# A two-layer hybrid encoder on 8 cores: the feed-forward's norm and transposition moved to its neighbours, and loads moved at two borders

### What does this kernel compute?

```
def rmsnorm(x, g): y = x * rsqrt(mean(x*x) + EPS); return y * g
layer 0: mixer = gated delta rule (4 heads) and latent attention (4 heads), joined, @ w_out
layer 1: mixer = Griffin block: causal conv + RG-LRU scan, times a GeLU gate, @ w_out
x = x + rmsnorm(mixer(rmsnorm(x, g0)), g1)
x = x + rmsnorm(cross_attention(rmsnorm(x, g2), mem), g3)
def swiglu(h, w_in, w_out):
    gate, up = split(h @ w_in, 2)          # w_in 1024 x 5632
    return (silu(gate) * up) @ w_out       # w_out 2816 x 1024
x = x + rmsnorm(swiglu(rmsnorm(x, g4)), g5)
```

### Which lines change?

It has four parts.

1. **First half of the feed-forward.** `pre_*` is gone. Inside the output stage's steps 16 to 18 ACT and DVE sum the squares of tiles 0 to 7, DVE scales both gains (in buffers of their own) and writes the 8 normed tiles, and SP turns them by DMA into hT. POOL issues the first and second groups' wg and wu in step 16; wout alone waits for x of tile 15.
2. **Second half.** The squares of tiles 8 to 15 follow the first half's last `actT`; the tiles are normed between the down-projection's `tmp` instructions and turned by DMA. The first group's weights of the second half stay where they were on POOL.
3. **Border of delta rule and output stage, layer 0.** e_w_out is loaded by POOL ahead of block 12. SP issues the gains, the first two pieces of x and fVW before the last two turns of `outa`, and fA and the other six pieces behind them. To free the place, q, k and v change places in qkvT.
4. **Start.** x is loaded first, into four buffers; the first four tiles are normed before the rotary tables are computed; wqkv and wz wait until the fourth tile of x has landed; PE waits for all four turns.

The Griffin block and the end are as before, and so is layer 1's border into the output stage. The core of the diff:

```
+def ffn_load(k, l, f, half, g):
+    pool = k.pool
+    w_in = k.dram["ffn_w_in"][l].rearrange("(kc kp) n -> kp kc n", kp=128)
+    s = g % 2
+    if g >= 2:
+        pool.wait_ge("pu", l, half, 4 * (g - 2) + 3)
+    elif half == 1:
+        pool.wait_ge("pu", l, 0, 4 * (9 + g) + 3)
+    pool.dma(f["wg"][s][:, :, :], w_in[:, :, g * 256:(g + 1) * 256]).then_inc(k.landed("wg%d" % s, l, half, g), 16)
+    pool.dma(f["wu"][s][:, :, :], w_in[:, :, DFF + g * 256:DFF + (g + 1) * 256]).then_inc(
+        k.landed("wu%d" % s, l, half, g), 16)
...
     pool.wait_ge("x", prev, 15)
+    for q in range(2):
+        pool.dma(f["wout"][:, q * 11:(q + 1) * 11, :], w_out[:, q * 11:(q + 1) * 11, :]).then_inc(
+            k.landed("wout%d" % q, ("ffn", l)), 16)
     for half in range(2):
-        load(half, 0)
-        if half == 0:
-            for q in range(2):
-                pool.dma(f["wout"][:, q * 11:(q + 1) * 11, :], w_out[:, q * 11:(q + 1) * 11, :]).then_inc(
-                    k.landed("wout%d" % q, ("ffn", l)), 16)
-        for g in range(1, 11):
-            load(half, g)
+        for g in range(0 if half else 2, 11):
+            ffn_load(k, l, f, half, g)
...
+def ffn_turn(k, l, f, i):
+
     sp = k.sp
+    sp.wait_ge("h", ("ffn", l), i)
+    if i % 8 >= 2:
+        sp.wait_ge("fhT%d" % (i % 2), l, i - 2)
+    sp.dma_t(f["hT"][:, :, (i % 8) * 128:(i % 8 + 1) * 128], f["hb"][i % 2][:, :]).then_inc(
+        k.landed("fhT%d" % (i % 2), l, i), 16)
+
+
+def ffn_sp(k, l, f):
+    k.sp.wait_ge("pu", l, 0, 43)
+    for i in range(8, 16):
+        ffn_turn(k, l, f, i)
...
+def ffn_sq_dve(k, l, f, prev, half):
+
+    dve = k.dve
+    for t in range(half * 8 + 1, half * 8 + 8, 2):
+        dve.wait_ge("x", prev, t)
+        if t >= 3:
+            dve.wait_ge("ssd", ("ffn", l), t - 2)
+        if t == 9:
+            dve.wait_ge("fhT1", l, 7)
+        xt = k.x[:, t, :]
+        dve.stt(f["hb"][1][:, :], xt, 1.0, xt, ALU.mult, ALU.mult, accum_out=f["ss"][:, t:t + 1]).then_inc(
+            k.up("ssd", ("ffn", l), t))
+
+
+def ffn_h(k, l, f, t):
+    dve = k.dve
+    dve.wait_ge("ssd", ("ffn", l), t // 8 * 8 + 7)
+    dve.wait_ge("rs", ("ffn", l), t // 8)
+    if t >= 2:
+        dve.wait_ge("fhT%d" % (t % 2), l, t - 2)
+    dve.stt(f["hb"][t % 2][:, :], k.x[:, t, :], f["rs"][:, t:t + 1], f["gains"][0][:, :], ALU.mult,
+            ALU.mult).then_inc(k.up("h", ("ffn", l), t))
...
+    pe.wait_ge("cmt", l, 15)
+    pe.wait_ge("cE", l, 15)
     for half in range(2):
-        pre_pe(k, ("ffn", l, half), 8, f["pre"])
+        for i in (6, 7):
+            pe.wait_ge("fhT%d" % (i % 2), l, half * 8 + i)
...
-        gain_scale(k, f["gain"], ("ffn5", l, half))
+        if half == 0:
+            ffn_sq_dve(k, l, f, prev, 1)
+            ffn_h(k, l, f, 8)
         for i in range(8):
+            if half == 0 and i + 9 < 16:
+                ffn_h(k, l, f, i + 9)
...
+        if s == 16:
+            sp.wait_ge("cO", l, 15)
+            ffn_gains(k, l, k.ff)
+    for i in range(8):
+        ffn_turn(k, l, k.ff, i)
...
+        if s == 16:
+            pool.wait_ge("cO", l, 15)
+            ffn_load(k, l, k.ff, 0, 0)
+            ffn_load(k, l, k.ff, 0, 1)
...
+        if s == 16:
+            act.wait_ge("cO", l, 15)
+            ffn_sq_act(k, l, k.ff, ("xa", l), 0)
+        if s == 17:
+            ffn_rs_act(k, l, k.ff, 0)
...
+        if s == 16:
+            dve.wait_ge("cO", l, 15)
+            ffn_sq_dve(k, l, k.ff, ("xa", l), 0)
+            for i in range(2):
+                dve.wait_ge("gain", ("ffn", l, 1))
+                ins = dve.ts(k.ff["gains"][i][:, :], k.ff["gains"][i][:, :], 32.0, None, ALU.mult)
+            ins.then_inc(k.up("gains", ("ffn", l)))
+            dve.wait_ge("gains", ("ffn", l))
+        if s >= 17:
+            for t in range(4 * (s - 17), 4 * (s - 17) + 4):
+                ffn_h(k, l, k.ff, t)
...
+    def load(t):
+        b = l0_buf(t)
+        sp.dma(f["xs"][b][:, :], x_in[:, t, :]).then_inc(k.landed("xs%d" % b, t), 16)
+
+    for t in range(4):
+        load(t)
+    gain_load(k, f["gain"], "l0", dr["norm_gains"][0, 0, :])
     sp.dma(k.identf[:, :], dr["ident_f32"]).then_inc(k.landed("c_identf"), 16)
+    cols_sp(k, "norm", f["prown"], [dr["e_q_norm"][0:1, :], dr["e_kv_norm"][0:1, :]], None)
+    cols_sp(k, "conv", f["prowc"], [dr["e_conv_w"][0, j:j + 1, :] for j in range(4)], None)
     sp.dma(f["invf"][:, :], dr["inv_freq"]).then_inc(k.landed("c_invf"), 16)
     sp.dma(f["posi"][:, :], dr["positions"].partition_broadcast(128)).then_inc(k.landed("c_pos"), 16)
-    for t in range(2):
-        sp.dma(f["xs"][t][:, :], x_in[:, t, :]).then_inc(k.landed("xs%d" % t, t), 16)
-    gain_load(k, f["gain"], "l0", dr["norm_gains"][0, 0, :])
-    cols_sp(k, "norm", f["prown"], [dr["e_q_norm"][0:1, :], dr["e_kv_norm"][0:1, :]], None)
-    cols_sp(k, "conv", f["prowc"], [dr["e_conv_w"][0, j:j + 1, :] for j in range(4)], None)
+    sp.dma(f["ones"][:, :], dr["ones_bf"]).then_inc(k.landed("c_ones"), 16)
+    for t in range(16):
+        b = l0_buf(t)
+        sp.wait_ge("h", "l0", t)
+        if t >= 4:
+            sp.wait_ge("lhT%d" % b, l0_back(t))
+        sp.dma_t(f["hT"][:, :, 16 + t * 128:16 + (t + 1) * 128], f["hb"][b]).then_inc(
+            k.landed("lhT%d" % b, t), 16)
+        if t < 2:
+            load(t + 4)
+        elif 4 <= t < 14:
+            load(t + 2)
...
     pool.dma(f["wlat"][:, :, :], w_in[:, :, 2048:2632]).then_inc(k.landed("wlat"), 16)
+    pool.wait_ge("xs3", 3)
...
+    gain_scale(k, f["gain"], "l0")
     for t in range(4):
         h(t)
+    cols_dve(k, "norm", f["pcoln"], 2, 2, 0)
+    cols_dve(k, "conv", f["pcolc"], 4, 12, 1)
+    trig()
...
+        if p == 7:
+
+            sp.wait_ge("gK", 15)
+            sp.wait_ge("pqg", 15)
+            ca_gains(k, 0, k.ca)
+            gd_sp_x(k, 0)
+            ca_values_load(k, 0, k.ca)
+            gd_sp_x(k, 1)
     sp.wait_ge("gmx0", 14)
     sp.wait_ge("gmx1", 15)
-    x_in = dr["x"].rearrange("(t p) d -> p t d", p=128)
     sp.wait_ge("gPO", 15)
     sp.wait_ge("pgz", 15)
-    for q in range(8):
-        sp.dma(k.x[:, 2 * q:2 * q + 2, :], x_in[:, 2 * q:2 * q + 2, :]).then_inc(k.landed("xin%d" % q), 16)
+    ca_scores_load(k, 0, k.ca)
+    for q in range(2, 8):
+        gd_sp_x(k, q)
...
+        if i == 12:
+            ca_wout_load(k, 0, k.ca, k.dram["e_w_out"][0].rearrange("(kc kp) n -> kp kc n", kp=128))
```

More of the change, by code:

```diff
@@ L378, in ffn_map @@
     f = {}
-    f["gain"] = m("gain", [D], F32)
+    f["gains"] = [m("fg%d" % i, [D], F32) for i in range(2)]
+    f["hb"] = [m("hb%d" % i, [D], BF16) for i in range(2)]
+    f["junk"] = m("junk", [D], BF16)
+    f["tmp"] = [m("tmp%d" % i, [D], F32) for i in range(2)]
+    f["sg"] = [f["tmp"][0][:, 0:512], f["tmp"][0][:, 512:1024]]
+    f["wg"] = [m("wg0", [8, 256], BF16)]
+    f["wu"] = [m("wu0", [8, 256], BF16)]
+    for n in ("ss", "rs", "pss", "prs"):
+        f[n] = m(n, [16], F32)
+    f["hT"] = m("hT", [8, 1024], BF16)
@@ L504, in ffn_dve @@
                 n += 1
[L505 removed]
+        if half == 0:
+            ffn_sq_dve(k, l, f, prev, 1)
+            ffn_h(k, l, f, 8)
         for i in range(8):
+            if half == 0 and i + 9 < 16:
+                ffn_h(k, l, f, i + 9)
             if i < 2:
                 dve.wait_ge("gu", l, half, 43)
[L509 removed]
+            post_dve(k, ("ffn", l), half * 8 + i, k.bank(4 + (i % 2) * 2, 2), f["gains"][1], k.post)
 def ffn(k, l, prev):
[L513 removed]
+    f = k.ff
     ffn_pool(k, l, f, prev)
[L515 removed]
+    ffn_sp(k, l, f)
     ffn_pe(k, l, f, prev)
@@ L716, in ca_map @@
     f = {}
+    f["wout"] = m("wout", [8, D], BF16)
     f["gm"], f["gp"], f["gy"] = (m("g%d" % i, [D], F32) for i in range(3))
-    f["wout"] = m("wout", [8, D], BF16)
+    f["hb"] = [m("hb%d" % i, [D], BF16) for i in range(2)]
+    f["VW"] = m("fVW", [8, D], BF16)
     f["A"] = m("fA", [8, D], BF16)
-    f["VW"] = m("fVW", [8, D], BF16)
-    f["hb"] = [m("hb%d" % i, [D], BF16) for i in range(2)]
     f["hT"] = [m("xhT%d" % i, [8, 128], BF16) for i in range(3)]
@@ L732, in ca_map, with ca_gains, ca_scores_load, ca_values_load @@
     return f
+def ca_gains(k, l, f):
+    sp = k.sp
+    ng = k.dram["norm_gains"]
+    for t, row in ((f["gm"], 1), (f["gp"], 2), (f["gy"], 3)):
+        sp.dma(t[:, :], ng[l, row, :].partition_broadcast(128)).then_inc(k.landed("cg", l, row), 16)
+def ca_scores_load(k, l, f):
+    k.sp.wait_ge("fast", 2 * l + 1)
+    k.sp.dma(f["A"][:, :, :].rearrange("p c n -> p (c n)"), k.fa[l]).then_inc(k.landed("cA", l), 16)
+def ca_values_load(k, l, f):
+    k.sp.wait_ge("fvst", 2 * l + 1)
+    k.sp.dma(f["VW"][:, :, :].rearrange("p c n -> p (c n)"), k.fv[l]).then_inc(k.landed("cVW", l), 16)
+def ca_wout_load(k, l, f, w_o):
+    for q in range(2):
+        k.pool.dma(f["wout"][:, q * 4:(q + 1) * 4, :], w_o[:, q * 4:(q + 1) * 4, :]).then_inc(
+            k.landed("wout%d" % q, "ca", l), 16)
 def ca_sp(k, l, f, free):
     sp = k.sp
```

(21 more changed lines are left out.)

161 lines of the change are left out of this document (72 added, 89 removed).

### What does the profiler show before the change?

How to read it: one execution, slowest core, us unless ns; L and a number is a source line. 1 busy time by engine, 2 the same in 40 slices (tenths; PEclk the granted TensorE clock), 3 DMA queues, 4 the chain that set the end, 5 groups by cost and what they waited for, 6 DMA issues and landing times.

```text
span 3118.2 us, 32467 instructions; the slowest of 8 cores (3083.3 to 3118.2 us)
## 1 busy us (share of the span) xinstructions
PE 2156.3 (69%) x11165; PEld 1037.3 (33%) x11165; DVE 1254.8 (40%) x1748; ACT 1064.2 (34%) x2002; POOL 431.5 (14%) x320
## 2 busy tenths in 40 slices
PE   1777576654655528858997995545527875997998
PEld 0222233332444413323443443212212332443443
DVE  3665543333445417741113214455534762213111
ACT  1564243332433314531113114455543542112111
POOL 0000000001122203320121111000002331111102
PEclk9998777876666659979998997777768996998999
DMA  8121288884122172257504610211022228623541
GB/s 146 41 48 25 46 146 150 156 144 105 26 49 48 25 217 43 44 88 98 68 1 69 80 14 13 28 17 17 0 59 70 41 41 130 80 28 85 78 55 54
DMA packets 379724, 208.37 MB, mean 67 GB/s; under 512 B 235302, under 2 KB 358376, under 8 KB 378412
## 3 DMA queue, kind: packets, MB, share of 16 engines
q0 software_dynamic: 133056, 90.20, 21.4%
q1 hardware_dynamic: 246508, 116.10, 16.3%
HBM read 222.08 MB, written 16.96 MB: 77 GB/s over the span
## 4 chain that ended last, share of the span: by engine, by line
PE 47%; DVE 19%; DMA 9%; ACT 9%; issue 8%; SPq 6%; POOL 1%; DVEq 0%; another core or an unknown queue 0%; ACTq 0%; POOLq 0%
PE ps L101 46%; SPq L170 5%; DVE xc L137 5%; DVE hb L137 2%; ACT junk L117 2%; ACT P L117 2%; DMA wg<-ffn_w_in 2%; ACT L117 1%; SPq L173 1%; DVE tm L137 1%; DVE mx L148 1%; DVE nb L132 1%; DMA W<-xa_wkv 1%; DMA wout<-o_w_out 1%; DMA g<-norm_gains 1%
## 5 line engine op out<-in xcount | busy, mean ns | idle before, releaser
L101 PE MATMUL ps<-hT,wg 128*128 128x512 bf16 x1408 | 342.5, 387 | 28.6 <-DMA wg<-ffn_w_in 23.6
L128 DVE TENSOR_TENSOR actT<-tmp,ps 128x512 bf16<-128x512 f32 x176 | 121.1, 688 | 538.7 <-PE ps L101 530.7
L101 PE MATMUL ps<-hT,wu 128*128 128x512 bf16 x1408 | 337.2, 383 | 0.0
L101 PE MATMUL ps<-wout,actT 128*128 128x512 bf16 x1408 | 304.5, 379 | 4.0 <-DVE actT L128 4.0
L117 ACT ACTIVATE tmp<-ps 128x512 f32<-128x512 f32 x176 | 105.1, 597 | 518.1 <-PE ps L101 518.0
L117 ACT ACTIVATE junk<-ps 128x1024 bf16<-128x1024 f32 x96 | 98.0, 1021 | 376.0 <-PE ps L101 376.0
L101 PE MATMUL ps<-hT,wy 128*128 128x512 bf16 x256 | 96.5, 560 | 162.1 <-ACT A L117 162.1
L101 PEld LDWEIGHTS ps<-hT,wg 128*128 128x128 bf16 x1408 | 139.2, 99 | 200.9 <-issue 40.5
L101 PEld LDWEIGHTS ps<-hT,wu 128*128 128x128 bf16 x1408 | 139.2, 99 | 171.2 <-issue 9.0
L101 PEld LDWEIGHTS ps<-wout,actT 128*128 128x128 bf16 x1408 | 137.4, 98 | 171.1 <-issue 5.8
L117 ACT ACT_TABLE_LOAD x95 | 121.9, 1283 | 118.1 <-PE ps L101 45.3
(11 more groups left out here) (269 smaller groups left out, 3472.2 us busy)
## 6 DMA issues: line engine op xcount, KB each, us to landing
wg<-ffn_w_in POOLq DMA_DIRECT2D x44, 512.0 KB, 6.1
wu<-ffn_w_in POOLq DMA_DIRECT2D x44, 512.0 KB, 8.5
wout<-ffn_w_out POOLq DMA_DIRECT2D x4, 2816.0 KB, 38.8
xs<-x SPq DMA_DIRECT2D x16, 512.0 KB, 4.7
W<-xa_wkv POOLq DMA_DIRECT2D x8, 1024.0 KB, 13.4
x_sb<-x SPq DMA_DIRECT2D x8, 1024.0 KB, 21.6
y<-x_sb SPq DMA_DIRECT2D x4, 2048.0 KB, 8.9
gain<-norm_gains SPq DMA_DIRECT2D x10, 512.0 KB, 5.4
```

Source lines behind the costliest of these rows:

```text
L101: ins = self.h.matmul(out, a, b, start=(start and i == 0), stop=(stop and i == n - 1))
L128: return self.h.tensor_tensor(out=out, in0=in0, in1=in1, op=op)
```

### How fast was the old version?

| | |
|---|---|
| median of 3 runs | 3117.53 us (3116.42 to 3258.13) |
| the profiled execution | 3119.59 us |
| its span, slowest core (core 6) | 3118.2 us (cores 3083.3 to 3118.2) |
| busy: PE, DVE, ACT, POOL | 69%, 40%, 34%, 14% |
| chain that ended last | PE 47%, DVE 19%, DMA 9%, ACT 9%, issue 8%, SPq 6% |

### What happened to the run time?

The kernel now needs 1.1% less time.

The changed kernel takes 3081.68 us (median of 3 runs, 3080.38 to 3085.13) against 3117.53 before: a ratio of 0.9889 (95% interval 0.986 to 0.9918), or 36 us less between the medians, where 45.5 less was forecast. In some executions one die has a lower granted clock and takes some per cent longer: the medians given here count them (3258.13 before is one), the ratios leave them out and are against the kernel before as run beside. The profiled execution's slowest core is now core 1, with a span of 3079.3 us.

| from ...

A forecast was written before the change was run, and what follows sets the result against it. PE, 47% of the chain, was taken as the bound, with time won in its idle and refills. -31.5 + 9 + 12 - 30 - 5 = -45.5 from 3119.59 gave 3074, as median 3072 us; range 3018 to 3100.

The forecast's parts named there:

- Between the halves, -31.5: Down-projection to second half, twice: PE transpositions hidden, next wait wg behind tile 7's addition; 15.8 won each, -31.5 us.
- Both layers: Second half's start: the 15.8 us won, with wg landing 5.8 after issue, taken for layer 0 and layer 1 alike.
- Tail into the first half, +9 and +12: Cross-attention's end to first gate matmuls: turns 5 to 7 held beside wout; +9 us in layer 0, +12 in layer 1.
- The part that looks like the largest gain: Cross-attention's tail into the feed-forward's first half, forecast to cost 9 us in layer 0 and 12 in layer 1.
- T: End of tile 15's `ty` in cross-attention's tail: forecast 10 us later, first gate matmul 43 us after it.
- Border, -30: Delta rule to output stage, once: earlier loads bring first scores 32 us forward, less 1 for e_w_out and 1 for refill.
- e_w_out's +1: Delta rule, block 12: the load's 1,024 packets take 13 us between pairs' turns, little waits; 1 us, bounds 0 to 6.
- Start, -5: Kernel start: load ends at about 61 to 62, last turn at 63, against first matmul at 68.14; -5 us, bounds -20 and +3.
- the loads start later: Kernel start: casting loads wait for the fourth tile of x and share with four turns, ending at about 61 to 62.
- the turns pass the loads: Rival at the first halves: turns take 3.0 to 4 us beside loads; 50 us less, 3022 us, chance 0.17.
- Mutual slowing: Rival at tails and start: turns and loads slow each other, 44 packet pairs per us; 3185 us, chance 0.05.
- The tail slipped: Rival at cross-attention's tail: tile 15's `ty` moves by 20, not 10, and the start wins nothing; 3097 us, chance 0.12.

### Why the prediction came out as it did

1. **Between the halves, -31.5; measured -23.8.** The mechanism held: PE's transpositions are gone, DVE's norms and the turns are covered, and what is next is wg behind tile 7's addition (idle 12.95 in layer 0, 11.5 forecast). Layer 0 gave 15.1 of 15.8. The step that failed is layer 1's: "Both layers" took layer 0's landing of 5.8 us for both. In layer 1 SP writes tiles 4 to 7 of y in the microsecond in which POOL issues wg. Before, a reload of the gain held that write back on SP's list to 2873, behind the weights; the change removed that reload and so moved the write, and I did not look for what stood behind it. wg lands 12.4 after issue and not 7.1: 4.5 of the missing 7.1 us by the run with y later. The other 2.6 are mostly a landing of 7.1 to 7.8 where 5.8 was forecast; its cause was not tried. The gain itself is read from the stages; no run undoes this part alone.
2. **Tail into the first half, +9 and +12; measured +13.5 and +11.3.** The part that looks like the largest gain and was forecast to cost did cost, and the run with this part undone gives it back. In the two slowest cores T moved by 11.2 from the first scores on (10 forecast): 8.35 on DVE up to `mx` (7.9), and 3.3 for the turn of P beside the gate weights (6.3 to landing against 3.0), for which I took 2; 0.4 came back elsewhere. From T on, 43.1 (43). Layer 0's stage is 3 longer than forecast in the median of cores.
3. **Border, -30; measured -22.8.** From the last turns Td to the scores -33.4 against -32, and by the path that was forecast: the first cross-attention turn, queued behind fA and six pieces of x, landed 11.6 us after its issue at 1119.19 (tile xhT, 1118:1121), and PE idled 2.79 for it. No run undoes this part alone. The step that failed is e_w_out's +1 (bounds 0 and 6), which cost 10.6. I placed it "at about 1005", "between turns of the pairs". The time was right: block 11's last product on POOL, `gz`, ended there. But it is not between turns, as POOL's and SP's rows of the kernel before show:

```profile
1004.30 1.16 POOL L159 TENSOR_TENSOR gz<-zs,onb 128x512 f32<-128x512 bf16 x1 [6.19 <-DVE outa L128]
...
1005.46 2.57 SPq L170 DMA_TRANSPOSE Td<-Y  x2
```

In the changed kernel all this comes 12 us earlier, and the load goes out in the microsecond of the two turns on which PE's next step waits:

```profile
993.61 1.55 POOL L165 DMA_DIRECT2D wout<-e_w_out  x2
...
993.66 3.22 SPq L170 DMA_TRANSPOSE Td<-Y  x2
```

A turn of 512 packets was held by as many of 2 KB. The price per packet was in hand, and so was the row with the two turns.

4. **Start, -5; measured -6.9 at the first matmul, -5.0 at the fourth group.** The end of the loads (59.7) sets the last turn (60.1), as worked out. But "the loads start later" played no part, by the run with the loads at once.
5. **Rivals.** That the turns pass the loads fell: 445 entries of 256 bytes went against 444 of 2 KB in 5 us. The Trainium skill, page "DMA: Bandwidth & Descriptors", section "Queues, rings and completion order", says that an engine drains a packet of some 9 to 17 descriptors from one queue before it switches. If a turn's entries of 256 bytes are such descriptors and are bundled, the trace disagrees; if each is a packet of its own, it agrees, and no row here tells which. The rival's time, 3022, is near what the kernel reaches with wout in pieces (3021 by the ratio), but by another sum: 3072 less 50 there, some 3082 less 58 here. Mutual slowing fell too: 89 pairs per us, not 44. The tail slipped by 11, not 20.
6. **Not forecast**: 4.4 us less between the fourth wlat group and the delta rule. Nine kernels with that code give 539.5 to 545.1 against 545.7 before, so part of it is scatter; it stays open.

By the stages the sum missed by some 14: 7.7 between the halves (4.5 of them y's write), 3.8 at the tails, 7.2 at the border (e_w_out's 9.6 less 2.4 won beside it), less the open 4.4. By the whole it missed by 10, since in the profiled executions the slowest core fell by 39 and the median core by 34; that part of the closeness is luck. The two large misses are of one kind: a transfer goes out in the microsecond in which another engine issues one that PE waits for, and I had not looked there on the other queue.

### What carries over to other kernels?

Where a transposition by DMA with small packets shares the engines with a large casting load, its time was its number of packets at the pace of the load's packets. So count packets, not bytes, and put the load where no turn is waited for, whole or in pieces between the loads that the next groups need. For each moved or newly early load, find the microsecond in which its engine reaches it and ask which short transfer on the critical path is issued beside it. A removed instruction frees all that stood behind it on its queue, and one of those may be a transfer that now collides.

### What did the runs show that I had not expected?

- Filling the queue of casting loads at 2.6 us or at 13.7 us makes no difference to turns issued from 20 on (first matmul 59.7 and 60.2); leaving it empty from 28 to 33 does (34.8).
- A 512 KB weight load, which landed in 7.1 to 7.8 us without that write, took 12.4 beside a 2 MB write of y from the other queue, although the write's 4 KB packets are over after 9.6. The Trainium skill's page "DMA: Bandwidth & Descriptors", section "Issuing engines are not separate DMA queues", says that transfers of all issuing engines end on the same 16 DMA engines and interleave; the trace agrees, by the 4.6 us between 12.4 and 7.8.
